# Mixing and the first head's choice go token tile by token tile inside the expert stage, and later choices take two steps to a batch

### Which function is being tuned?

```python
xl = xl + g1 * yl
hl2 = rmsnorm(xl, norm2_g[i]) * (1.0 + sc2) + sh2
xl = xl + g2 * peer_ffn(hl2, peer_q_w[i], peer_sub_keys[i], peer_u[i], peer_v[i])
...
q = (t @ q_w).reshape(n, PEER_H, 2, PEER_DQ // 2)
s = jnp.einsum('thpd,hpnd->thpn', q.astype(f32), sub_keys.astype(f32))
s1, i1 = lax.top_k(s[:, :, 0], PEER_TOPK)
s2, i2 = lax.top_k(s[:, :, 1], PEER_TOPK)
cand_s = (s1[..., :, None] + s2[..., None, :]).reshape(n, PEER_H, PEER_TOPK * PEER_TOPK)
cand_i = (i1[..., :, None] * PEER_NKEYS + i2[..., None, :]).reshape(n, PEER_H, PEER_TOPK * PEER_TOPK)
top_s, pos = lax.top_k(cand_s, PEER_TOPK)
idx = jnp.take_along_axis(cand_i, pos, axis=-1)
gates = jax.nn.softmax(top_s, axis=-1).astype(h.dtype)
...
act = jax.nn.gelu(jnp.einsum('chkd,cd->chk', u_tab[i_c], x_c))
return jnp.einsum('chk,chkd->cd', g_c * act, v_tab[i_c])
```

### What was edited?

`mixed_stage` is gone, and its work stands in `peer_stage`, one tile after the other, with the sum of squares on ScalarE. Head 0 is projected and matched for each tile by itself, and chosen for each tile by itself; GpSimd waits for the list of the tile it gathers for. The choice of heads 2 to 7 takes two steps to a batch and starts four batches earlier; that of head 1 keeps three.

```diff
@@ -3027,63 +3027,6 @@
     core.retire(rw_consts=RW_CONSTS)
 
-def mixed_stage(core, m):
...
@@ -3108,9 +3051,17 @@
 
 HEADS_AHEAD = 3
 UNIT_BATCHES = UNIT // PER_BATCH
-CHOICES = {UNIT_BATCHES * h: h + 1 for h in range(PEER_H - 1)}
-CHOICE_STEPS = 3
-RAISED = {b + 12 // CHOICE_STEPS: h for b, h in CHOICES.items()}
+CHOICE_LEAD = 4
+CHOICES = {max(UNIT_BATCHES * h - CHOICE_LEAD, 0): h + 1 for h in range(PEER_H - 1)}
+
+
+def choice_steps(h):
+
+    return 3 if h == 1 else 2
+
+
+RAISED = {b + 12 // choice_steps(h): h for b, h in CHOICES.items()}
+Q_BANKS, S_BANKS = (4, 0), (5, 6)
 HEAD_PIECES = 8
 HEAD_STARTS = {h: UNIT_BATCHES * (h - HEADS_AHEAD) + 2 for h in range(HEADS_AHEAD, PEER_H)}
 PROJECTED_AT = {b + piece: (h, piece) for h, b in HEAD_STARTS.items() for piece in range(HEAD_PIECES)}
@@ -3127,11 +3078,15 @@
     q_copied, scored = core.semaphore_of("peer_q_copied"), core.semaphore_of("peer_scored")
     s_copied = core.semaphore_of("peer_s_copied")
     shifted, raised = core.semaphore_of("peer_shifted"), core.semaphore_of("peer_raised")
+    projected = core.semaphore_of("peer_first_projected")
     chosen, listed = core.semaphore_of("peer_chosen"), core.semaphore_of("peer_listed")
     landed = [core.semaphore_of(f"rows_landed{s}") for s in range(G_SLOTS)]
     dots, acts = core.semaphore_of("dots_ready"), core.semaphore_of("acts_ready")
     weighed, diagonal = core.semaphore_of("coefs_weighed"), core.semaphore_of("diagonal_made")
     dve_freed, pe_freed = core.semaphore_of("rows_freed_dve"), core.semaphore_of("rows_freed_pe")
+    rows_in, x_mixed = core.semaphore_of("mod_rows_in"), core.semaphore_of("mix_x_made")
+    root, h2_made = core.semaphore_of("mix_root"), core.semaphore_of("mix_rows")
+    turned, hT_made = core.semaphore_of("mix_turned"), core.semaphore_of("mix_hT_made")
     steps = core.dve_steps
     first = core.w_taken
@@ -3157,7 +3112,13 @@
         coef = core.sb(ctx, "expert_coef", [P, G_BATCHES, PER_BATCH])
         diag = core.sb(ctx, "expert_diag", [P, G_BATCHES, PER_BATCH, P])
         acc = core.sb(ctx, "expert_sum", [P, TT, D])
+        ss = core.sb(ctx, "ss1", [P, TT])
         block = ctx.enter_context(nc.Block())
+
+        def turned_bank(t, k):
+
+            at = k * P
+            return 2 * t + at // BANK, at % BANK
 
         def tile_of(n):
             return n % UNIT // PEER_TOP
@@ -3191,8 +3152,10 @@
         def _(pool):
             for n in range(EXPERTS):
                 slot = n % G_SLOTS
-                if n % UNIT == 0:
-                    pool.wait_ge(listed.sem, listed.at(n // UNIT + 1))
+                if n < UNIT and n % PEER_TOP == 0:
+                    pool.wait_ge(listed.sem, listed.at(n // PEER_TOP + 1))
+                elif n % UNIT == 0:
+                    pool.wait_ge(listed.sem, listed.at(n // UNIT + 2))
                 if n >= G_SLOTS:
                     before = n - G_SLOTS
                     if before % DVE_EVERY:
@@ -3211,7 +3174,7 @@
                 if pieces[0] == 0:
                     core.w_wait(pe, first + h)
                     if h >= 2:
-                        pe.wait_ge(q_copied.sem, q_copied.at(h - 1))
+                        pe.wait_ge(q_copied.sem, q_copied.at(h))
                 weights = core.w_item(first + h)
                 per = 2 * KD // HEAD_PIECES
                 for i in range(per * pieces[0], per * (pieces[-1] + 1)):
@@ -3222,13 +3185,37 @@
                 if pieces[-1] == HEAD_PIECES - 1:
                     last.then_inc(core.w_used, 1)
 
+            def turn(t):
+
+                pe.wait_ge(h2_made.sem, h2_made.at(t + 1))
+                for k in range(KD):
+                    bank, at = turned_bank(t, k)
+                    last = pe.transpose(core.ps[:, bank, at:at + P], core.h2[:, t, k * P:(k + 1) * P], core.ident[:])
+                last.then_inc(turned.sem, 1)
+
+            def project_tile(t):
+
+                pe.wait_ge(hT_made.sem, hT_made.at(t + 1))
+                for half in range(2):
+                    for k in range(KD):
+                        last = pe.matmul(core.ps[:, Q_BANKS[t], half * P:(half + 1) * P],
+                                         core.w_item(first)[:, k, half * P:(half + 1) * P],
+                                         core.hT[:, k, t * P:(t + 1) * P], start=(k == 0), stop=(k == KD - 1))
+                last.then_inc(projected.sem, 1)
+
+            def match_tile(t):
+
+                pe.wait_ge(q_copied.sem, q_copied.at(t + 1))
+                for half in range(2):
+                    last = pe.matmul(core.ps[:, S_BANKS[t], half * P:(half + 1) * P],
+                                     qT[:, 0, half, t * P:(t + 1) * P], keys[:, half, :], start=True, stop=True)
+                last.then_inc(scored.sem, 1)
+
             def match(h):
 
-                pe.wait_ge(q_copied.sem, q_copied.at(h + 1))
-                if h == 0:
-                    pe.wait_ge(keys_in.sem, keys_in.at(32))
+                pe.wait_ge(q_copied.sem, q_copied.at(h + 2))
                 if h >= 2:
-                    pe.wait_ge(s_copied.sem, s_copied.at(h - 1))
+                    pe.wait_ge(s_copied.sem, s_copied.at(h))
                 for t in range(TT):
                     for half in range(2):
                         r = 2 * t + half
@@ -3236,7 +3223,17 @@
                                          keys[:, 2 * h + half, :], start=True, stop=True)
                 last.then_inc(scored.sem, 1)
 
-            for h in range(HEADS_AHEAD):
+            core.w_wait(pe, first)
+            turn(0)
+            project_tile(0)
+            turn(1)
+            pe.wait_ge(keys_in.sem, keys_in.at(32))
+            match_tile(0)
+            project_tile(1)
+            match_tile(1)
+            pe.wait_ge(projected.sem, projected.at(2))
+            pe.sem_inc(core.w_used, 1)
+            for h in range(1, HEADS_AHEAD):
                 project(h, range(HEAD_PIECES))
                 match(h)
             opened = set()
@@ -3261,15 +3258,45 @@
 
         @block.scalar
         def _(act):
+            def rate(t):
+
+                act.wait_ge(x_mixed.sem, x_mixed.at(t + 1))
+                core.act_steps.done(act, act.activation(acc[:, t, :], core.x[:, t, :], ACT.Square, scale=1.0 / 32,
+                                                        accum_out=ss[:, t:t + 1]))
+                act.activation(ss[:, t:t + 1], ss[:, t:t + 1], ACT.Sqrt, bias=core.eps[:, 0:1]).then_inc(root.sem, 1)
+
+            def keep_turned(t):
+
+                act.wait_ge(turned.sem, turned.at(t + 1))
+                for half in range(2):
+                    ks = slice(half * KD // 2, (half + 1) * KD // 2)
+                    last = act.activation(core.hT[:, ks, t * P:(t + 1) * P],
+                                          core.ps[:, turned_bank(t, 0)[0] + half, :].rearrange("p (k n) -> p k n", n=P),
+                                          ACT.Copy)
+                last.then_inc(hT_made.sem, 1)
+
+            def copy_tile(t):
+
+                act.wait_ge(projected.sem, projected.at(t + 1))
+                act.activation(qT[:, 0, :, t * P:(t + 1) * P],
+                               core.ps[:, Q_BANKS[t], 0:2 * P].rearrange("p (m n) -> p m n", m=2),
+                               ACT.Copy).then_inc(q_copied.sem, 1)
+
             def copy_q(h):
                 act.wait_ge(core.w_used, first + h + 1)
                 if h >= 2:
-                    act.wait_ge(scored.sem, scored.at(h - 1))
+                    act.wait_ge(scored.sem, scored.at(h))
                 act.activation(qT[:, h % 2], core.ps[:, h % 2, :].rearrange("p (m n) -> p m n", m=2),
                                ACT.Copy).then_inc(q_copied.sem, 1)
 
+            def raise_tile(t):
+
+                act.wait_ge(shifted.sem, shifted.at(t + 1))
+                part = gates[:, 0, t * PEER_TOP:(t + 1) * PEER_TOP]
+                act.activation(part, part, ACT.Exp).then_inc(raised.sem, 1)
+
             def raise_gates(h):
-                act.wait_ge(shifted.sem, shifted.at(h + 1))
+                act.wait_ge(shifted.sem, shifted.at(h + 2))
                 act.activation(gates[:, h, :], gates[:, h, :], ACT.Exp).then_inc(raised.sem, 1)
 
             def gelu(b):
@@ -3277,9 +3304,17 @@
                 act.activation(coef[:, b % G_BATCHES, :], dot[:, b % G_BATCHES, :],
                                ACT.Gelu_apprx_tanh).then_inc(acts.sem, 1)
 
-            for h in range(HEADS_AHEAD):
+            for t in range(TT):
+                rate(t)
+            keep_turned(0)
+            copy_tile(0)
+            keep_turned(1)
+            copy_tile(1)
+            raise_tile(0)
+            copy_q(1)
+            raise_tile(1)
+            for h in range(2, HEADS_AHEAD):
                 copy_q(h)
-            raise_gates(0)
             gelu(0)
             for b in range(BATCHES):
                 if b + 1 < BATCHES:
@@ -3298,7 +3333,26 @@
 
         @block.vector
         def _(dve):
-            def choose(h):
```

(109 more changed lines are left out.)

### What did one profiled run look like?

How to read it: one execution, slowest core, us unless ns; L and a number is a source line. 1 busy time by engine, 2 the same in 40 slices (tenths; PEclk the granted TensorE clock), 3 DMA queues, 4 the chain that set the end, 5 groups by cost and what they waited for, 6 DMA issues and landing times. The chain is left out here.

```text
span 3427.7 us, 48060 instructions
## 1 busy us (share of the span) xinstructions
PE 2959.3 (86%) x18799; PEld 2368.9 (69%) x18799; DVE 2539.5 (74%) x4430; ACT 1325.2 (39%) x2181; POOL 384.2 (11%) x281
## 2 busy tenths in 40 slices
PE   7976865656556599989999999999998999999899
PEld 4856752222211388968888887888897888888787
DVE  3677648999998788667878756988856886567655
ACT  1042111111111244475454545444445445455643
POOL 1010005545555200000000000000000000000000
PEclk9998887887787799999999999999998999999999
DMA  8932339999999786516859541968652764553253
GB/s 353 383 139 105 121 115 415 414 412 404 412 409 415 326 362 245 196 48 242 326 208 364 192 149 67 371 238 334 266 192 79 318 262 183 185 197 124 87 184 123
DMA packets 122951, 853.91 MB, mean 249 GB/s; under 512 B 17412, under 2 KB 18436, under 8 KB 20868
## 3 DMA queue, kind: packets, MB, share of 16 engines
q1 hardware_dynamic: 85604, 582.56, 44.1%
q0 software_dynamic: 36864, 268.45, 19.1%
q10 hardware_dynamic: 288, 0.26, 0.0%
HBM read 850.11 MB, written 1.11 MB: 248 GB/s over the span
## 5 line engine op out<-in xcount | busy, mean ns | idle before, releaser
L204 DVE TENSOR_TENSOR w_lo<-w_ring,w_hi 128x2048 fp32r<-128x2048 f32 x319 | 729.3, 2288 | 362.2 <-ACT w_hi L199 362.2
L700 PE MATMUL ps<-h_pair,w_hi 128*128 128x512 f32 x2560 | 889.7, 397 | 2.6 <-PEq L1047 1.3
L199 ACT ACTIVATE w_hi<-w_ring 128x2048 fp32r<-128x2048 f32 x326 | 623.0, 1913 | 371.8 <-PE ps L288 280.8
L704 PE MATMUL ps<-h_pair,w_lo 128*128 128x256 f32 x2560 | 665.7, 281 | 0.0
L700 PEld LDWEIGHTS ps<-h_pair,w_hi 128*128 128x128 f32 x2560 | 464.3, 188 | 93.0 <-issue 4.0
L704 PEld LDWEIGHTS ps<-h_pair,w_lo 128*128 128x128 f32 x2560 | 483.0, 189 | 29.2
L3250 PE MATMUL ps<-expert_rows,expert_diag 128*128 128x512 f32 x412 | 278.9, 814 | 223.1 <-ACT expert_diag L3294 223.1
L272 DVE CUSTOM_DVE_ANT_0 a_ring<-a_ring,cond_row 128x1024 f32<-128x1024 f32 x288 | 343.3, 1243 | 60.8 <-DMA a_ring<-in_t_stream 58.8
L3250 PEld LDWEIGHTS ps<-expert_rows,expert_diag 128*128 128x128 f32 x412 | 90.1, 242 | 390.3 <-ACT expert_diag L3294 318.2
L3203 POOL DMA_INDIRECT expert_rows<-in_experts,expert_idx x206 | 280.1, 1360 | 486.1 <-DVE expert_idx L3372 241.1
L3390 DVE CUSTOM_DVE_ANT_0 expert_rows<-expert_rows,h 128x1024 f32<-128x1024 f32 x206 | 246.9, 1221 | 52.5 <-DMA expert_rows<-in_experts,expert_idx 52.3
(11 more groups left out here) (473 smaller groups left out, 4848.6 us busy)
## 6 DMA issues: line engine op xcount, KB each, us to landing
w_ring<-in_w_stream SPq DMA_DIRECT2D x376, 1024.0 KB, 4.9
a_ring<-in_a_stream SPq DMA_DIRECT2D x108, 1024.0 KB, 7.8
a_ring<-in_t_stream SPq DMA_DIRECT2D x36, 1024.0 KB, 10.0
a_ring<-in_m_stream SPq DMA_DIRECT2D x8, 1024.0 KB, 7.4
alibi<-in_alibi SPq DMA_DIRECT2D x3, 2048.0 KB, 9.3
cond_row<-in_cond_row SPq DMA_DIRECT2D x8, 512.0 KB, 3.9
expert_rows<-in_experts,expert_idx POOLq DMA_INDIRECT x206, 11.8
gates<-mod_rows SPq DMA_DIRECT2D x3, 1024.0 KB, 5.7
```

Source lines behind the costliest of these rows:

```text
L199: act.activation(self.w_halves(n)[0], self.w_item(n), ACT.Copy).then_inc(self.hi_made, 1)
L204: pool.tensor_tensor(self.w_halves(n)[1], self.w_item(n), self.w_halves(n)[0], ALU.subtract).then_inc(self.lo_made, 1)
L700: both = lambda: pe.matmul(core.ps[:, bank, :], w_hi[:, k, cols], core.h_pair[:, :, k, :], start=k == 0, stop=k == KD - 1)
L704: pe.matmul(core.ps[:, bank, 0:T], w_lo[:, k, cols], core.h_split[0][:, k, :], start=False, stop=False)
```

### How fast was the old version?

| what | value |
|---|---|
| time, median of three | 3437.64 us (3428.24 to 3441.56) |
| profiled execution | 3429.53 us |
| its span | 3427.7 us |
| mean granted TensorE clock | 0.934 |
| PE busy | 2959.3 us (86%) |
| DVE busy | 2539.5 us (74%) |
| ACT busy | 1325.2 us (39%) |
| gathers (L3203), issued from 506.65 us | 256 of 1 MB |

### Did it help?

New time over old: 0.9932, so faster.

The changed kernel takes 3406.86 us in the median of 7 runs (3401.99 to 3416.45) against 3429.73 us (3425.13 to 3441.56) before; the ratio is 0.9932, 95% interval 0.9912 to 0.9951.

The account below looks back on a forecast made before the run. The prediction took DMA transfers to set the pace, about 5.05 us a batch, so an earlier first gather ends the stage earlier: 17.5 (opening) + 8 (dips) - 3 (late slots) = 22 us saved, giving 3416 us, range 3402 to 3431.

Parts of the forecast that it names:

- Opening: From first mixing product to first gather: only tile 0 stands ahead, about 26.5 us instead of 44.3, gathers some 17.5 us earlier.
- Dips: Gather batches, end of each choice: rate falls to 369 GB/s for 10 us; 1 to 1.5 us a head mostly go, 8 us.
- The wait of GpSimd: Gather queue at a choice's end: waits for slots that VectorE frees, 29.1 us in 90, while the transfer rate falls.
- Late slots of head 1: Start of the batches: VectorE starts about 499 us with rows waiting, head 1 keeps three steps, slots late at first: 3 us lost.
- Later stages just start earlier: Everything behind the expert-row stage: claimed only to start earlier, with no term of its own in the 22 us.
- The strongest way to slower: Batches: VectorE, with choices in 11 of 16, becomes the limit, slots late all through, stage stretches: 3450 us; slower 0.03.

### Why was the prediction right?

The main cause is the opening: it was forecast that with one tile ahead of the first gather instead of two, gathers would start 17.5 us earlier, and since the transfers set the pace, that this would reach the end of the stage. Gathers started 15.8 us earlier (28.5 us behind the first mixing product instead of 44.3), the stage got 19.1 us shorter, and the kernel 22.9 us faster, 3406.86 us against 3429.73; 3416 had been forecast from a baseline of 3437.64. When the first gather was held back by 10.5 us, until both tiles' lists were there, the stage got 7.9 us longer. With the new opening and the old schedule of choices it was 10.6 us shorter than before, with the old opening and the new schedule 5.4 us. So on top of the new opening the new schedule is worth 8.5 us.

The mechanism held, but several terms of the sum were off, and the total came out near because they went both ways. (The sum itself has two slips of half a microsecond: the terms of the opening add up to 26.0 us and not 26.5, and 17.5 + 8 - 3 is 22.5.) A "dip" below is a stretch of some 10 us in which the transfers fall well below 422 GB/s, and "transfer time lost" is what all windows of 10 us from 520 to 1130 us lack to that rate, 14.9 us before and 5.5 after.

- **Opening, 17.5 us forecast, 15.8 measured.** The projection of the first tile took 5.63 us, not 3.5. Of these 2.1 us, 1.8 are TensorE's granted clock: the same 32 matmul records took 3.84 us for the second tile at 1.00 and 5.63 for the first at a mean of 0.66, since only eight transposes now stand ahead of it and the clock comes back to 1.00 within it. Only 0.3 us is the width, 3.84 us for half the columns of 7.14. The choice of one tile took 10.1 us from its first copy to its list (480.15 to 490.22 us), where that of both had taken 16.7, not 9.0: the row-wise operations halve in number, but each of the short ones keeps much of its length (the comparison with the counts 0.42 us at half the size against 0.69). Against that, the transposes of tile 1, which TensorE makes in between, took 1.04 us at the full clock and not the 1.9 taken from a row at half of it.
- **Dips, 8 us forecast, 9.4 measured.** VectorE is equally busy (9.86 us in 10) in windows with and without a dip, and what matters is how many steps of a choice come in one batch. In the new opening, three steps to a batch lose 18.1 or 19.5 us of transfer time, two steps 5.5 or 6.3, wherever the choice starts. The stage is 703.7 or 705.3 us with three and 695.2 or 695.7 with two. The forecast priced a dip at 1 to 1.5 us a head, and before it was about 2. The wait of GpSimd that it took as the sign of a dip, 29.1 us in 90, is not one by itself: it is 24.7 us in the changed kernel, which has no dip in those 90 us. That VectorE's lag is what frees slots late was not measured as such.
- **Late slots of head 1, 3 us forecast.** VectorE began at 503.93 us, not 499, and the eleventh gather waited 10.19 us for its slot, where before it waited 6.01 us. But ten gathers were on their way, and the transfers stayed at 424, 421 and 422 GB/s from 500 to 530 us. From 15 to 105 us behind the first gather 1.9 us were lost, and 1.4 before. So this cost about 0.5 us as far as single traces tell (the other kernels with the new opening lost 2.0 to 2.4 us there, one 4.2), and it is already in the 9.4.
- **The sum.** Behind the first gather 5 us were forecast and 3.3 measured, although the dips fell by 9.4. Two things that were not in the sum took the rest back. One is the end of the transfers. These are windows of 1 us of the kernel before and then of the changed one, as the last rows land (start and end in us, then the length, busy time of PE, PEld, DVE, ACT and POOL, granted clock, DMA share, GB/s); the very last line is from the timeline of the changed kernel:

```profile
1160.00:1161.00 1.00, 1.00 (x3) 0.17 (x1) 1.00 (x3) 0.00 (x0) 0.00 (x0) 0.50 0.75 311
1161.00:1162.00 1.00, 1.00 (x2) 0.35 (x2) 0.96 (x4) 0.49 (x2) 0.00 (x0) 0.50 0.20 82
1162.00:1163.00 1.00, 1.00 (x3) 0.43 (x3) 1.00 (x2) 0.00 (x0) 0.00 (x0) 0.86 0.08 33
1163.00:1164.00 1.00, 0.93 (x3) 0.10 (x1) 1.00 (x3) 0.00 (x0) 0.00 (x0) 1.00 0.00 0
```

```profile
1136.00:1137.00 1.00, 0.00 (x0) 0.00 (x0) 1.00 (x3) 0.00 (x0) 0.00 (x0) 0.50 1.04 434
1137.00:1138.00 1.00, 0.25 (x1) 0.25 (x2) 0.96 (x4) 0.49 (x2) 0.00 (x0) 0.50 0.50 205
1138.00:1139.00 1.00, 1.00 (x2) 0.48 (x3) 1.00 (x2) 0.00 (x0) 0.00 (x0) 0.50 0.20 82
1139.00:1140.00 1.00, 1.00 (x2) 0.44 (x2) 1.00 (x3) 0.00 (x0) 0.00 (x0) 0.50 0.06 8
...
1141.00:1142.00 1.00, 1.00 (x2) 0.50 (x2) 1.00 (x1) 0.39 (x2) 0.00 (x0) 0.50 0.08 33
1142.00:1143.00 1.00, 1.00 (x3) 0.31 (x2) 1.00 (x2) 0.00 (x0) 0.00 (x0) 0.76 0.06 25
1143.00:1144.00 1.00, 0.92 (x3) 0.09 (x1) 0.39 (x2) 0.00 (x0) 0.00 (x0) 1.00 0.04 16
...
1144.28 1.23 DVE L3452 CUSTOM_DVE_ANT_0 expert_rows<-expert_rows,h 128x1024 f32<-128x1024 f32 x1 [0.90 <-DMA expert_rows<-in_experts,expert_idx]
```

  Before, full rate ends at 1160 us and the last bytes come within 3 us. After, it ends at 1137 us, 23 us earlier, but then a share of 0.06, which is one of 16 DMA engines, works on alone until 1144 us. A gather is complete when its last part is, and the last rows' products wait for it. So in the account of the transfers about 4 us of the gain went into that tail. VectorE itself did not stand still for 4 us: the last line shows it idle for 0.90 us ahead of the last product. If the tail cost the stage more than that, it was by rows that came late in the batches before, and no run shows this. The other thing is a small one: the first gathers now share the transfer time with the last of the projection weights, 1.05 MB issued at 492.73 us, some 2.5 us at 422 GB/s, while before these had landed ahead of them. The kernel that held the first gather back fits this: there the weights had landed too, and from the first gather to the last byte it took about 2.5 us less than the changed kernel. The weights were not moved alone.
- **The second block.** "Later stages just start earlier" was 4 us short: they took 2247.1 us against 2251.1. The same instructions of VectorE, compared in both traces, come 19.3 us earlier up to 2000 us of the kernel before, 22.9 at 2160, 25.3 at 2680 and 23.3 at the end. The granted clock goes along with it: 0.91 before and 1.00 after in the stretch that starts at 2040 us (40 us long; 2021 in the changed kernel), 0.83 and 0.90 in the one from 2580 us (100 us; 2557), and 1.00 and 0.96 from 3132 us (83 us; 3107), where 2 us are lost again. Over all kernels here this part took 2243 to 2259 us without its code being touched, so nothing of it is put down to the change; that the measured 22.9 us lie so near to the forecast 22 owes some of its closeness to it, and this part is luck.

The strongest way to slower, VectorE as the limit all through, did not come: leaving out the choices of heads 2 to 7, 85 us of its work, shortened the stage by only 1.4 us, with 2.3 us more of transfer time lost in head 1.

### What carries over to other kernels?

Where a long transfer-bound stage waits for a list, build the list for the smallest part that lets the transfers start; most of that time reaches the end (7.9 of 10.2 us here) as long as the buffers cover the time until the consumer is free. Background work on a consumer with little to spare should be handed out evenly: the same work in portions of three cost 8 to 10 us of the stage over portions of two. When halving a batch, do not halve durations: look at the rows of short instructions, which shrink less, and at the granted clock at which a row was taken. A shorter run-up can put the same matmuls into a stretch of the lower clock (5.63 us against 3.84 here).

### What was new about the hardware?

- The 16 DMA engines do not end together. In the kernels that hand out choices in two steps, and in the one without the later choices, a single engine (share 0.06, about 25 GB/s) goes on for 3 to 5 us at the end; in those with three steps and in the kernel before the last bytes come within 3 us of the end of full rate. That reads as if pauses in the stream let the slow engine catch up, so that removing them leaves part of the time in its tail; this is inferred from eight traces, no run changed it alone. How much of the stage this costs is open, as VectorE waited only 0.90 us for the last rows. The Trainium skill, page "DMA: Bandwidth & Descriptors", section "Why a DMA increments its semaphore by 16 and not by 1", says that the engines of one transfer finish independently and the semaphore counts all of them; the trace agrees, the last product starting only at 1144.28 us, behind a wait for the DMA. Its section "Latency and other measured facts" says that two of the 16, numbers 7 and 15, are usually slower; the trace shows one slow engine and not which.
- A DMA share of 0.98 to 1.00 does not mean full rate: in the dips the share is 0.94 to 1.00 while the rate falls, by up to 20% (338 GB/s at 0.96, against 422). The rate is what to read.
